# Spreading the way back's transfers, moving the exponents' matmuls and an addition to the gate

**Profiler page.** The page is one execution under the profiler, slowest core; times in us unless marked ns, Lnnn a source line. Parts: engine busy times, 40 slices in busy tenths (PEclk is TensorE's granted clock), DMA queues, the critical chain, the costliest instruction groups (busy, mean ns, idle before and its releaser), DMA issues.

```text
span 1305.4 us, 26890 instructions; the slowest of 8 cores (1286.9 to 1305.4 us)
## 1 busy us (share of the span) xinstructions
PE 1093.4 (84%) x9376; PEld 807.1 (62%) x9376; DVE 638.6 (49%) x1257; ACT 574.7 (44%) x1147; POOL 446.5 (34%) x450
## 2 busy tenths in 40 slices
PE   0259978898988788787559878899999999999996
PEld 0147767787665445454355545678686867768683
DVE  3437768978564255445687656322233322222231
ACT  2267667766554555555556656312131312212120
POOL 1515766776542201000156645113131212313102
PEclk9989989999999899899969989899999999999998
DMA  9974885452399778634678766401010100101000
GB/s 288 233 242 147 213 231 187 162 169 76 101 136 160 112 153 128 138 71 174 193 250 257 245 234 195 210 1 66 1 66 2 65 33 33 66 1 66 1 34 33
DMA packets 47411, 168.79 MB, mean 129 GB/s; under 512 B 5296, under 2 KB 13232, under 8 KB 44336
## 3 DMA queue, kind: packets, MB, share of 16 engines
q1 hardware_dynamic: 40656, 126.81, 28.8%
q0 software_dynamic: 4752, 24.53, 14.0%
q10 hardware_dynamic: 1872, 15.73, 3.5%
HBM read 162.06 MB, written 46.82 MB: 160 GB/s over the span
## 4 chain that ended last, share of the span: by engine, by line
PE 58%; DMA 11%; DVE 10%; issue 9%; ACT 7%; POOL 3%; SPq 1%; DVEq 0%; ACTq 0%; POOLq 0%
PE psum L944 24%; PE psum L966 12%; PE psum L637 5%; DMA x<-xp 4%; DMA x_s<-xb 3%; PE psum L725 2%; PE psum L617 2%; PE psum L712 2%; DVE cv L1401 2%; PE psum L620 2%; DMA m_t<-m 2%; DMA qT_s<-qT_own 2%; POOL xs L1810 2%; ACT cv L1069 1%; ACT xs L990 1%
## 5 line engine op out<-in xcount | busy, mean ns | idle before, releaser
L944 PE MATMUL psum<-hfT,Wfi 128*128 128x256 bf16 x2816 | 314.0, 274 | 2.4 <-DVE hfT L1714 2.4
L944 PEld LDWEIGHTS psum<-hfT,Wfi 128*128 128x128 bf16 x2816 | 276.2, 98 | 37.6 <-issue 3.1
L1750 DVE TENSOR_TENSOR gu<-psum,sg 128x256 bf16<-128x256 f32 x176 | 73.9, 424 | 211.1 <-ACT sg L1313 209.6
L1313 ACT ACTIVATE sg<-psum 128x256 f32<-128x256 f32 x176 | 66.7, 384 | 241.1 <-PE psum L944 240.0
L1810 POOL TENSOR_SCALAR xs<-x,st 128x1024 f16<-128x1024 f32 x55 | 158.1, 2875 | 9.7 <-POOL st L1804 9.7
L966 PE MATMUL psum<-Wfo,gu 128*128 128x512 bf16 x704 | 153.3, 379 | 0.0
L637 PE MATMUL psum<-hT,Wk 128*128 128x258 bf16 x1024 | 128.7, 281 | 8.8 <-DVE cv L1404 6.3
L966 PEld LDWEIGHTS psum<-Wfo,gu 128*128 128x128 bf16 x704 | 68.9, 98 | 81.4
L637 PEld LDWEIGHTS psum<-hT,Wk 128*128 128x128 bf16 x1024 | 100.1, 100 | 24.7 <-issue 9.6
L1970 POOL TENSOR_TENSOR xb<-tt,xb 128x1024 f32<-128x1024 f32 x12 | 28.1, 2346 | 227.2 <-DVE tt L1773 227.2
L603 PE MATMUL psum<-ident_h,xs 128*128 128x128 f16 x512 | 42.6, 232 | 70.1 <-POOL xs L1810 50.4
(11 more groups left out here) (246 smaller groups left out, 1836.8 us busy)
## 6 DMA issues: line engine op xcount, KB each, us to landing
x<-xp SPq DMA_DIRECT2D x67, 512.0 KB, 4.8
wm<-w_mod SPq DMA_DIRECT2D x32, 512.0 KB, 4.0
wfi_s<-w_fi POOLq DMA_DIRECT2D x16, 704.0 KB, 17.5
Wfi<-wfi_s ACTq DMA_DIRECT2D x7, 1408.0 KB, 9.3
xb<-xp SPq DMA_DIRECT2D x16, 512.0 KB, 4.7
out<-oo SPq DMA_DIRECT2D x16, 512.0 KB, 2.9
x_s<-xb SPq DMA_DIRECT2D x13, 512.0 KB, 6.0
Wfo<-wfo_s SPq DMA_DIRECT2D x2, 2816.0 KB, 15.2
```

What stands on the lines that cost most here:

```text
L944: ins = pe.matmul(banks[m % 4][:, half * 256:(half + 1) * 256], lhsT=Wfi[kc][:, c0:c0 + 128], rhs=hfT_ring[gi % 2][:, kc, :], start=(kc == ...
L1313: act.activation(out=sg_ring[m % 3], in_=banks[m % 4][:, 0:256], func=AF.Silu).then_inc(s_sg, 1)
L1750: dve.tensor_tensor(out=gu[f], in0=banks[m % 4][:, 256:512], in1=sg_ring[m % 3], op=ALU.mult).then_inc(s_gu, 1)
```

**Starting point.**

- time, median of 3 runs (lowest to highest): 1309.17 us (1306.25 to 1316.39)
- the profiled execution: its own time: 1306.96 us
- the profiled execution: span of the slowest core (all cores): 1305.4 us (1286.9 to 1305.4)
- TensorE busy, whole span: 1093.4 us (84%)
- VectorE, ScalarE, GpSimd busy: 638.6, 574.7, 446.5 us
- 700 to 750 us: TensorE, VectorE busy: 42.79, 36.26 us of 50
- 700 to 750 us: DMA share, rate: 0.79, 265 GB/s
- granted clock 650 to 700 us, 700 to 750 us: 0.74, 1.00

**Reference program.**

```python
h_m = rms_norm(h_fwd + h_bwd, g_mlstm_out.reshape(N_HEADS_M, HEAD_DIM_M))
h_m = (jax.nn.sigmoid(o_m.astype(jnp.float32)) * h_m.reshape(b, s, M_W)).astype(x.dtype)
mix = jnp.concatenate([att, h_m], axis=-1) @ w_out
x = x + gate1 * mix
hff = rms_norm(x, g_norm2) * (1.0 + scale2) + shift2
gte, up = jnp.split(hff @ w_ffn_in, 2, axis=-1)
x = x + gate2 * ((jax.nn.silu(gte) * up) @ w_ffn_out)
```

**Patch.** The list of events gets two new kinds. `opb` is the second part (four matmuls) of the output projection's first half, and E's matmuls come between the two parts. `o1` is the addition of 1 to the gate's tanh, in the own steps before it is stored, in place of `th` in each chunk of the way back. The scores come before the state's matmuls, and `rs` comes before the next chunk's `tb` and `cb`. A group's four tensors are loaded one per chunk instead of all in one, and four slices of Wfi are loaded as eight halves over chunks 2 to 13 instead of whole in chunks 3, 5, 7 and 9.

```diff
--- before.py
+++ after.py
@@ -19,7 +19,7 @@
 NFC = DFF // 128
 NG = 67
 WV = 552
-NO_PSUM = ("tb", "cb", "th", "thl", "qe", "hg", "cf", "dg", "wo", "endA", "hs", "sq", "rs", "fs", "fx")
+NO_PSUM = ("tb", "cb", "opb", "o1", "thl", "qe", "hg", "cf", "dg", "wo", "endA", "hs", "sq", "rs", "fs", "fx")
 ROWS = (1, 2, 0) + tuple(range(3, NT))
 LN_HALF = math.log(0.5)
 LN_E = math.log(0.25 / math.sqrt(128.0))
@@ -146,6 +146,11 @@
                 m = -(-len(mixed) // (len(heavy) - j))
                 L += mixed[:m]
                 mixed = mixed[m:]
+    for u in range(4):
+        for i in range(2):
+            at_o = L.index(("o", u, i))
+            at_k = next(j for j in range(at_o, len(L)) if L[j][0] in ("k", "q"))
+            L.insert(at_k + 1, ("o1", u, i))
     assert att == [("po", NT - 1), ("aT", NT - 2), ("aT", NT - 1)]
     back = order_b()
     rest = [("kt", 15, 0), ("po", NT - 1), ("thl", 0), ("kvf", 12), ("kt", 15, 1), ("E", 15), ("kvf", 13), ("aT", NT - 2), ("bq", 15),
@@ -167,10 +172,12 @@
             L.append(("hs", n + 2))
         if O:
             L.append(("op", n + 3, 0))
-        if R:
-            L.append(("th", n + 1))
         if C:
-            L += [("E", n), ("kvb", n), ("S", n)]
+            L.append(("E", n))
+        if O:
+            L.append(("opb", n + 3))
+        if C:
+            L += [("S", n), ("kvb", n)]
         if n == -3:
             L += [("fx", 1), ("xt", 16, 1)]
         if R:
@@ -179,10 +186,10 @@
             L.append(("op", n + 3, 1))
         if P:
             L.append(("hT", n + 2))
+        if R:
+            L.append(("rs", n + 1))
         if C and n:
             L += [("tb", n - 1), ("cb", n - 1)]
-        if R:
-            L.append(("rs", n + 1))
         if n == -2:
             L += [("fs", 1)]
         if n == -3:
@@ -886,11 +893,19 @@
                 if half == 0:
                     pe.wait_ge(s_wout, 8)
                     pe.wait_ge(s_at[k % 3], 16 * (k // 3 + 1))
-                for kc in range(8):
-                    if half == 0 and kc == 4:
-                        pe.wait_ge(s_rd["hT"], k + 1)
+                for kc in range(4 if half == 0 else 8):
                     ins = pe.matmul(b, lhsT=mixT_ring[k % 3][:, kc, :], rhs=Wout[kc][:, half * 512:half * 512 + 512],
                                     start=(kc == 0), stop=(kc == 7))
+                if half:
+                    ins.then_inc(s_mm["op"], 1)
+
+            def opb(key):
+                n = key[1]
+                k = k_of(n)
+                b = singles[ev.slot[("op", n, 0)]]
+                pe.wait_ge(s_rd["hT"], k + 1)
+                for kc in range(4, 8):
+                    ins = pe.matmul(b, lhsT=mixT_ring[k % 3][:, kc, :], rhs=Wout[kc][:, 0:512], start=False, stop=(kc == 7))
                 ins.then_inc(s_mm["op"], 1)
 
             def ft(key):
@@ -904,7 +919,7 @@
 
             step = {"hx": hx, "xt": xt, "v": v, "k": conv, "q": conv, "kt": kt, "kv": kv, "gt": gt, "gc": gc, "kvh": kvh,
                     "kava": kava, "qa": qa, "o": o, "go": go, "sp": sp_, "sc": sc, "po": po, "aT": aT, "kvf": kvf,
-                    "g1": g1, "endA": endA, "bq": bq, "E": E, "S": S_, "Rf": R, "Rb": R, "kvb": kvb, "hT": hT, "op": op}
+                    "g1": g1, "endA": endA, "bq": bq, "E": E, "S": S_, "Rf": R, "Rb": R, "kvb": kvb, "hT": hT, "op": op, "opb": opb}
             for key in ev.order:
                 if key[0] in step:
                     step[key[0]](key)
@@ -929,7 +944,7 @@
                                            in_=xf_ring[t][:, kc * 128:(kc + 1) * 128], identity=ident_h)
                 ins.then_inc(s_mm["xt"], 1)
 
-            pe.wait_ge(s_wfi, 16 * 9)
+            pe.wait_ge(s_wfi, 16 * 13)
             for kind in ("E", "bq", "Rf", "Rb", "kvb"):
                 pe.wait_ge(s_rd[kind], NT)
             for gi in range(NT // 2):
@@ -1211,12 +1226,14 @@
                     act.wait_ge(s_mm["g1"], 1)
                 act.activation(out=qe_t.rearrange("p (a b) d -> p a (b d)", a=2), in_=pairs[ev.slot[("bq", key[1])]], func=AF.Exp,
                                bias=lnq).then_inc(s_rd["bq"], 1)
-                if k in (3, 5, 7, 9):
-                    load_wfi(4 + (3, 5, 7, 9).index(k))
+                if k in (2, 4, 5, 7, 8, 10, 11, 13):
+                    j = (2, 4, 5, 7, 8, 10, 11, 13).index(k)
+                    p, half = 4 + j // 2, slice(DFF * (j % 2), DFF * (j % 2) + DFF)
+                    if j == 0:
+                        act.wait_ge(s_endA, 5)
+                    act.dma_start(out=Wfi[p][:, half], in_=wfi_s[p][:, half]).then_inc(s_wfi, 16)
 
             def load_wfi(p):
-                if p == 4:
-                    act.wait_ge(s_endA, 5)
                 act.dma_start(out=Wfi[p], in_=wfi_s[p]).then_inc(s_wfi, 16)
 
             def E(key):
@@ -1682,10 +1699,10 @@
                                                    in1=hf_t[:, h, :], op0=ALU.mult, op1=ALU.add)
                 ins.then_inc(s_rd["Rb"], 1)
 
-            def th(key):
-                k = k_of(key[1])
-                dve.wait_ge(s_th[k % 2], 16 * (k // 2 + 1))
-                dve.tensor_scalar(out=thl_ring[k % 2], in0=thl_ring[k % 2], scalar1=1.0, scalar2=None, op0=ALU.add).then_inc(s_th1, 1)
+            def o1(key):
+                u, i = key[1:]
+                dve.wait_ge(s_rd["o"], 2 * u + i + 1)
+                dve.tensor_scalar(out=tho_ring[i], in0=tho_ring[i], scalar1=1.0, scalar2=None, op0=ALU.add).then_inc(s_th1, 1)
 
             def kvb(key):
                 k = k_of(key[1])
@@ -1717,7 +1734,7 @@
 
             step = {"hx": hx, "xt": xt, "k": conv, "q": conv_last, "kt": kt, "kv": kv, "gt": gt, "gc": gc, "kvh": kvh, "kava": kava,
                     "go": go, "sp": sp_, "po": po, "kvf": kvf,
-                    "dg": dg, "g1": g1, "wo": wo, "endA": endA, "S": S_, "th": th, "Rb": Rb, "kvb": kvb, "op": op}
+                    "dg": dg, "g1": g1, "wo": wo, "endA": endA, "S": S_, "o1": o1, "Rb": Rb, "kvb": kvb, "op": op}
             for key in ev.order:
                 if key[0] in step:
                     step[key[0]](key)
@@ -1920,7 +1937,7 @@
             def hg(key):
                 k = k_of(key[1])
                 pool.wait_ge(s_rd["Rb"], k + 1)
-                pool.wait_ge(s_th1, k + 1)
+                pool.wait_ge(s_th[k % 2], 16 * (k // 2 + 1))
                 if k:
                     pool.wait_ge(s_hg, k)
                 pool.tensor_tensor(out=hg_t.rearrange("p h d -> p (h d)"), in0=thl_ring[k % 2],
@@ -2021,9 +2038,9 @@
                 if S >= 1 and i < 3 and 19 + 3 * (S - 1) + i < 48:
                     load_wm(19 + 3 * (S - 1) + i)
 
-            def o(key):
+            def o1(key):
                 u, i = key[1:]
-                sp.wait_ge(s_rd["o"], 2 * u + i + 1)
+                sp.wait_ge(s_th1, 2 * u + i + 1)
                 sp.dma_start(out=th_s[2 * u + i], in_=tho_ring[i]).then_inc(d_th[i], 16)
 
             def aT(key):
@@ -2069,14 +2086,11 @@
                 src = w_out[:, q, :] if q < 8 else xp[51 + n]
                 sp.dma_start(out=xb_ring[q % 3], in_=src).then_inc(s_xb[q % 3], 16)
 
-            def load_group(g):
+            def load_part(g, part):
                 if g >= 2:
                     sp.wait_ge(s_mm["Rb"], 4 * (g - 1))
-                u, s = 3 - g, s_grp[g % 2]
-                sp.dma_start(out=kTb_ring[g % 2], in_=kT_s[u]).then_inc(s, 16)
-                sp.dma_start(out=qTb_ring[g % 2], in_=qT_s[u]).then_inc(s, 16)
-                sp.dma_start(out=kwb_ring[g % 2], in_=kw_s[u]).then_inc(s, 16)
-                sp.dma_start(out=vgb_ring[g % 2], in_=vg_s[u]).then_inc(s, 16)
+                ring, src = ((kTb_ring, kT_s), (qTb_ring, qT_s), (kwb_ring, kw_s), (vgb_ring, vg_s))[part]
+                sp.dma_start(out=ring[g % 2], in_=src[3 - g]).then_inc(s_grp[g % 2], 16)
 
             def load_chunk(k):
                 n = NT - 1 - k
@@ -2112,7 +2126,7 @@
                 sp.wait_ge(s_endA, 5)
                 load_th(1)
                 load_chunk(0)
-                load_group(1)
+                load_part(1, 0)
                 load_chunk(1)
                 load_chunk(2)
 
@@ -2132,8 +2146,10 @@
                 if k + 3 < NT:
                     sp.wait_ge(s_mm["Rf"], k + 1)
                     sp.dma_start(out=cfl_ring[k % 3], in_=cf_s[NT - 1 - k - 3]).then_inc(s_cfl[k % 3], 16)
-                if k in (3, 7):
-                    load_group((k + 5) // 4)
+                if k < 3:
+                    load_part(1, k + 1)
+                elif k < 11:
+                    load_part((k + 5) // 4, (k + 1) % 4)
 
             def op(key):
                 k = k_of(key[1])
@@ -2148,7 +2164,7 @@
                 if q + 3 < 8 + NT:
                     load_xb(q + 3)
 
-            step = {"v": v, "xt": xt, "k": k, "o": o, "aT": aT, "kt": kt, "kvf": kvf, "wo": wo, "endA": endA, "thl": thl, "Rf": Rf, "hg": hg, "op": op}
```

(1 more changed line is left out.)

**Effect.** The kernel now needs 0.8% more time.

The changed kernel takes 1320.07 us in the median of 14 runs (1316.48 to 1333.64), the kernel before 1309.87 us in the same rounds (1306.25 to 1323.84). The ratio is 1.008, with a 95% interval of 1.006 to 1.010: it is slower, by some 10 us.

What follows compares the result with a forecast made beforehand. The prediction took the way back to be held by late xb stores, for which SyncE waits before issuing the next loads, behind transfer bursts. Sum: 1309 - 8 (spreading) + 2 (additions) = 1303 us, range 1294 to 1311 us.

Steps and rivals of the forecast that it cites:

- Spreading the transfers gives 8 us back: Way back: spreading bursts of group tensors and weight slices recovers 8 us, not 15, of waits behind late xb stores.
- nine chunks to 9.46 us: Way back, PT at 673.73 to 758.91 us: nine chunks averaged 9.46 us against 8.0 undisturbed, an excess of 13 us.
- 2 us of the additions may reach the end, from VectorE's time: Own steps: eight double-width additions cost half-idle VectorE up to 13 us, of which 2 us may reach the end.
- the 13 I allowed: Own steps: upper bound on VectorE's time for the eight double-width additions, 8 x 1.6 = 13 us.
- The exponents' matmuls start no earlier and the second part behind them holds up the residual addition: 0 per chunk: Way-back chunks: PSUM pair frees no sooner; four later matmuls delay residual addition, scores and second half; net 0 per chunk.
- The strongest way to the other side: Late half projection adds 0.5 us per chunk, additions delay TensorE 8 us, stores stay late: 1316 us; over 1% slower 0.05.
- The addition's 0.80 us in a chunk is worth nearly nothing: Way-back chunks: removing the gate addition frees 0.80 us of VectorE before the state update, but gains nearly nothing.

**Why the prediction was wrong.**

**The main cause.** The kernel became 10 us slower, 1320.07 us after 1309.87, because the change made SyncE issue two urgent loads late: each now stood in SyncE's fixed order behind a wait. On the way back the last of a group's four tensors (v) used to be issued with the other three, some four chunks ahead of its use. Now it was issued about one chunk ahead, behind the wait for a store that took 11.22 us to land, and the scores of the group's first chunk waited for it, in two groups. Stores had landed as late before (11.89 us); the load that could not bear it was new. Issuing it one chunk earlier took the way back from 143.8 to 134.7 us and the ratio to the kernel before from 1.008 to 1.0034. In the last own step the gate's store had to wait for the new addition and held up the weight loads behind it. Issuing those loads first took the last own step, from tanh to tanh of its gate, from 26.6 to 21.3 us. With both repairs the kernel was at 0.9967 of the kernel before, 15 us less than the changed kernel in these two stretches.

**"Spreading the transfers gives 8 us back."** This is the step that failed, and its sign was wrong: the way back became 6.7 us longer. I had averaged nine chunks to 9.46 us, and taken the excess for a cost of every burst, worked off through the stores. The chunks, taken from one VectorE product PT to the next, one per chunk, were not alike. On the slowest core five of them lay 8.06 to 8.40 us apart and one 8.99; two early ones took 9.69 and 9.49 us, at a granted clock of 0.53 (near the 1.2 GHz level) and 0.82, where the chunk after them had 1.00 (2.4 GHz). The rest of the excess was one gap of 16.03 us, in which VectorE waited for a late load of the gate:

```profile
742.88 1.22 DVE L1651 TENSOR_TENSOR PT<-psum,Em 128x1024 bf16<-128x1024 f32 x1
...
757.97 0.43 DVE L1688 TENSOR_SCALAR thl<-thl 128x512 f32<-128x512 f32 x1 [6.53 <-DMA thl<-th_s]
...
758.91 1.22 DVE L1651 TENSOR_TENSOR PT<-psum,Em 128x1024 bf16<-128x1024 f32 x1
```

The load was issued at 749.34, right behind a burst of four group tensors, and took 8.53 us to land. So there was one stall to win, at one burst, and the changed kernel won it: in the mean of the cores this gap fell from 15.5 to 8.4 us, 7 of the 8 us that I had counted. That the size fits is luck, as it had come from an average. What the prediction put at nothing was the price: I never asked when each spread part is needed. The spread gave the last part about one chunk to be issued and to land, where the wait for a store alone can take longer than a chunk. So two new stalls came, gaps of 14.1 and 14.8 us in place of 8.4 us.

**"2 us of the additions may reach the end, from VectorE's time."** The size was 5.5 us and the mechanism another. The eight additions take 0.69 us each, 5.5 us in all, not the 13 I allowed; I had doubled the 0.80 us of one in a crowded chunk. That VectorE is half idle in these steps was not in the rows I named, which show the way back; from 580 to 640 us it was busy for 34.3 of 60 us. That the stretch grew by the same 5.5 us is chance. The Trainium skill ("VectorE: DVE Perf Modes", section "Mode 2×_2P") says that an operation with one tensor source in SBUF may use both of VectorE's read ports for it and give two results per cycle. The trace agrees: 1024 fp32 columns took 686 ns by this addition and 512 columns 0.43 us (757.97 above), while the product of 512 fp32 columns out of PSUM took 692 ns. With the additions in place and only the store moved, the step was as short as before; what cost the time was that the store waited for the addition, and loads for the store.

**"The exponents' matmuls start no earlier and the second part behind them holds up the residual addition: 0 per chunk."** The mechanism was right, the 0 was not: the late part made the residual addition wait 1.44 us and the chunk 8.40 us instead of 8.01 to 8.15. The strongest way to the other side had named it with 0.5 us; it was about 0.3. On the whole kernel's time it was worth almost nothing. With the first half of the projection in one piece again the ratio went from 1.008 to 1.0074, and with both repairs it was 0.9980 in one piece against 0.9967 split, intervals that overlap. The waits for transfers took back what a shorter chunk gave: with the half in one piece VectorE's two waits for the scores were 12.4 to 18.1 us per core in place of 8.6 to 14.5.

**"The addition's 0.80 us in a chunk is worth nearly nothing."** Right: putting it back into the changed kernel made a chunk about 0.1 us longer.

**The other side.** The predicted way to a slower kernel, 1316 us, had the right two places, the way back and the own steps, but held the late stores for something that would merely stay, not for something that the spread would newly expose loads to. Nor do its terms give its time: 0.5 us in 16 chunks and 8 us in the own steps add up to 1325 us. The range of 1294 to 1311 us missed the measured 1320.

**What stays open.** The transfers' spread was not run alone on the kernel before, so it is likely but not shown that it removed the old stall. With both repairs the whole way back is 134.3 us against 137.1 in the kernel before, so the repaired change as a whole gains a little, but what of this is the spread's is not shown. Nor were groups and weight slices told apart. The new order of scores and state was not run alone either; with the half in one piece a chunk took 8.04 to 8.15 us, as in the kernel before, so there is little for it to have cost. And the second new stall is only in part repaired: 14.8 us between the two PTs, 11.5 with the tensor one chunk earlier, 10.9 with both repairs.

**What to carry to other kernels.**

A load that is moved later, or split, has to be checked against two times: when its data is first needed, and how long the queue in front of it may be blocked by a wait for something else. Bursts have one virtue: their last part is early. When a store is made to wait for one more operation, list what stands behind it in the same issuing engine's order; moving loads ahead of it cost nothing here and shortened the step by 5.3 us. And look at the single intervals of a loop before you average them: one gap of twice the length has another cause, and another price, than nine slightly long ones.

**What the runs showed of the hardware.**

- One engine's transfers can hold each other up before any data moves: SyncE issued nothing for 9.0 us (731.5 to 740.5 us) while it waited for one store. The DMA engines were busy meanwhile with what had been issued before (a share of 0.92, 296 GB/s); but the bytes were not the whole of the delay of the tensor behind, since with the same bytes and one reordered issue the way back was 9.1 us shorter. The Trainium skill ("DMA: Bandwidth & Descriptors", section "Issuing engines are not separate DMA queues") says that issuing from several engines saves only the sequencer's time of initiating, since all transfers end on the same DMA engines. No run here moved a load to another engine; what this case's runs show is that time in the issuing engine can be large if it holds waits: in the last own step reordering alone gave back 5.3 us.
- The store of the same 512 KB took 6.59 to 11.22 us to land within three chunks of one core (median on the way back 6.6; in the kernel before 5.85 to 11.89 in two chunks that follow each other). A load's lead time should be judged by the long ones.
- Eight halves of a weight slice instead of four whole ones landed in 6.8 us in the median instead of 9.5 on the way back, with the same bytes; the stores of x1 did not land sooner for it (6.6 us in the median, before 6.0).
